# A hybrid attention layer on one core: linear outputs reordered by quadrants, query projections placed earlier, three weight splits moved between engines

### What is the reference?

```python
def forgetting_attention(q, k, v, log_f):            # 8 heads of 64, 1024 positions
    c = jnp.cumsum(log_f, axis=1).transpose(0, 2, 1)
    for i in range(S // Q_BLOCK):                     # query tiles of 128
        s = jnp.einsum('bhqd,bhkd->bhqk', qf[:, :, q0:L], kf[:, :, :L])
        s = s + c[:, :, q0:L, None] - c[:, :, None, :L]
        p = jax.nn.softmax(jnp.where(mask, s, -jnp.inf), axis=-1)
        outs.append(jnp.einsum('bhqk,bhkd->bhqd', p, vf[:, :, :L]))

def gla_chunked(q, k, v, log_a):                      # 4 heads, keys 64, values 128, chunks of 64
    b = jnp.cumsum(to_chunks(log_a), axis=3)
    q_dec, k_inv = qc * jnp.exp(b), kc * jnp.exp(-b)
    att = jnp.where(causal, jnp.einsum('bhncd,bhnsd->bhncs', q_dec, k_inv), 0.0)
    o_intra = jnp.einsum('bhncs,bhnse->bhnce', att, vc)
    kv = jnp.einsum('bhncd,bhnce->bhnde', kc * jnp.exp(b_last - b), vc)
    # s_prev: scan of state = decay * state + kv over the 16 chunks
    return o_intra + jnp.einsum('bhncd,bhnde->bhnce', q_dec, s_prev)

def reference(...):                                   # one layer, x is 1024 x 1024
    x = x + 0.5 * rms_norm(swiglu(rms_norm(x, g1), ...), g2)
    x = x + rms_norm(hybrid_mixer(rms_norm(x, g3), ...), g4)     # both attentions side by side, then w_mix_out
    x = x + rms_norm(memory_cross_attention(rms_norm(x, g5), rms_norm(mem, g6), ...), g7)   # 4 heads, 256 rows
    x = x + 0.5 * rms_norm(swiglu(rms_norm(x, g8), ...), g9)
    return rms_norm(x, g_final)
```

### What was edited?

In the linear attention the four heads' products of a tile come first, then the state matmuls in the order of the four 64 x 64 quadrants of the array; the odd heads' outputs go to free columns of banks 0 and 1 (`og_head`). All of a tile's outputs are issued together, and `gla_first` of the next tile follows them. ScalarE squares the outputs in two instructions and waits for the next tile's `gla_first`. In the forgetting attention the first projection of the next pair's queries goes into pieces at steps 4 to 11 at four places within a step, in place of steps 7 to 11 at one place. Its weight's high half is made at step 1 in place of 3, and its low half by GpSimd in place of VectorE. In the memory attention the low halves of the first two output weights go from VectorE to GpSimd, and later splits are put after some copies. The products and the sums are the same.

```diff
 PLACE_FREE = place_free()
+
+
+QUERY_PIECES = {(4, "values"): (0, 4), (5, "scores"): (4, 7), (5, "turn"): (7, 9), (6, "values"): (9, 11), (7, "turn"): (11, 13),
+                (8, "turns"): (13, 16), (9, "turns"): (16, 19), (10, "turns"): (19, 22), (11, "turns"): (22, 24)}
...
             return 2 if i % 2 else 4
+
+        def og_head(h):
+            return ps[:, h // 2, P:2 * P] if h % 2 else ps[:, 2, tile_of(h // 2)]
...
+            for p in range(PAIRS):
+                n = S_Q + 2 * p + 2
+                pool.wait_ge(d_lo_done, S_0 + n)
+                pool.wait_ge(d_hi_done, S_0 + n + 1)
+                for (lo, src), (hi, _) in zip(split_parts(n, 1), split_parts(n, 0)):
+                    gp.tensor_tensor(lo, src, f32(hi), ALU.subtract).then_inc(d_lo_done, 1)
+
             pool.wait_ge(gv_done, NT)
...
+            pool.wait_ge(d_lo_done, S_0 + S_MO)
+            pool.wait_ge(mq_done, 16)
+            for n in (S_MO, S_MO + 1):
+                pool.wait_ge(d_hi_done, S_0 + n + 1)
+                for (lo, src), (hi, _) in zip(split_parts(n, 1), split_parts(n, 0)):
+                    gp.tensor_tensor(lo, src, f32(hi), ALU.subtract).then_inc(d_lo_done, 1)
             for i in range(NT):
...
                         split_qk(p, a // 2 if p else 1, 1, h)
-                if p < PAIRS and a in (3, 6):
-                    high_s(S_Q + 2 * p + (2 if a == 3 else 3))
+                if p < PAIRS and a in (1, 6):
+                    high_s(S_Q + 2 * p + (2 if a == 1 else 3))
                 if 1 <= g <= FOX_N and FOX_ORDER[(g - 1) % 16][1] >= 4:
...
                 act.wait_ge(og_done, 2 * i + 2)
-                sc.activation(o_tile[i % 2][:, HT:D], ps[:, 2, :], ACT.Square).then_inc(o_sq_done, 1)
+                act.wait_ge(att_done, min(2 * i + 4, 2 * NT))
+                act.wait_ge(kv_done, min(2 * i + 4, 15))
+                squares = o_tile[i % 2][:, HT:D].rearrange("p (g c d) -> p g c d", g=2, c=2)
+                sc.activation(squares[:, :, 0, :], ps[:, 2, 0:2 * P].rearrange("p (g d) -> p g d", g=2), ACT.Square)
+                sc.activation(squares[:, :, 1, :], ps[:, 0:2, P:2 * P], ACT.Square).then_inc(o_sq_done, 1)
...
                                       ACT.Copy).then_inc(m_pt_kept, 1)
-                for n in (S_MO + 4, S_MO + 5):
-                    high_s(n)
+                high_s(S_MO + 4)
                 for t in range(2):
                         high_mo(0)
+                        high_s(S_MO + 5)
                     high_s(S_MO + 6 + t)
...
                 here, nxt = S_Q + 2 * p, S_Q + 2 * p + 2
-                if 7 <= a < 12:
-                    project(nxt, 0, 7, 5 * (a - 7), min(5 * (a - 6), 24))
                 if 12 <= a < 15:
...
+            def next_queries(p, a, ahead_of):
+                piece = QUERY_PIECES.get((a, ahead_of))
+                if p < PAIRS and piece:
+                    project(S_Q + 2 * p + 2, 0, 7, piece[0], piece[1])
+
             def attend_fox(g):
                 behind = a == 4 or a == 0 and p > 0
+                next_queries(p, a, "scores")
                 if not behind and g < FOX_N and g > 0:
                     project_next(p, a)
+                next_queries(p, a, "values")
                 if unit_valued(g) is not None:
                     attend_values(unit_valued(g))
+                next_queries(p, a, "turn")
                 if unit_valued(g - 1) is not None:
                     turn_back(unit_valued(g - 1))
+                next_queries(p, a, "turns")
                 if a > 0 or p == 0:
...
                 else:
-                    pe.wait_ge(att_kept, i)
-                    pe.wait_ge(state_done, 2 * i)
+                    pe.wait_ge(og_done, 2 * i)
                 for g in range(2):
...
-            def gla_out(i, s):
-                if s:
-                    pe.wait_ge(og_done, 2 * i + 1)
-                else:
-                    pe.wait_ge(att_masked, i + 1)
-                    pe.wait_ge(state_done, 2 * i + 1)
-                    wait(pe, o_normed, i)
-                for h in (s, s + 2):
-                    g, rows = h // 2, slice(h % 2 * GLA_C, h % 2 * GLA_C + GLA_C)
-                    last = mm(ps[:, 2, tile_of(h)], att_t[i % 2][:, h, :], S[:, i, 512 + P * h:512 + P * h + P],
-                              start=True, stop=False, skip_group_check=True)
-                    for r in range(2):
-                        n = 2 * i + r
-                        if n > 0:
-                            last = mm(ps[r * GLA_C:(r + 1) * GLA_C, 2, tile_of(h)],
-                                      S[rows, i, QD + P * g + r * GLA_C:QD + P * g + (r + 1) * GLA_C], states[rows, n % 4, g, :],
-                                      start=False, stop=r == 1, skip_group_check=True)
-                last.then_inc(og_done, 1)
+            def gla_out(i):
+                pe.wait_ge(att_masked, i + 1)
+                pe.wait_ge(state_done, min(2 * i + 2, 15))
+                wait(pe, o_normed, i)
+                for h in range(4):
+                    mm(og_head(h), att_t[i % 2][:, h, :], S[:, i, 512 + P * h:512 + P * h + P],
+                       start=h != 2, stop=False, skip_group_check=True)
+                for g in range(2):
+                    for c in range(2):
+                        rows = slice(c * GLA_C, c * GLA_C + GLA_C)
+                        for r in range(2):
+                            n = 2 * i + r
+                            if n > 0:
+                                last = mm(og_head(2 * g + c)[r * GLA_C:(r + 1) * GLA_C, :],
+                                          S[rows, i, QD + P * g + r * GLA_C:QD + P * g + (r + 1) * GLA_C],
+                                          states[rows, n % 4, g, :], start=False, stop=r == 1, skip_group_check=True)
+                        if g:
+                            last.then_inc(og_done, 1)
...
                 gr_tile(i)
-                if i in (1, 4):
-                    gla_first(i // 4)
-                if i in (2, 3):
-                    gla_out(0, i - 2)
+                if i == 1:
+                    gla_first(0)
                 if i in (4, 5):
                     turn_o(0, i - 4)
-                if i in (5, 6):
-                    gla_out(1, i - 5)
+                if i in (2, 5):
+                    gla_out(i // 3)
+                    gla_first(i // 3 + 1)
             for i in range(NT):
-                if i + 2 < NT:
-                    gla_first(i + 2)
                 pe.wait_ge(o_t_lo, 2 * i + 2)
...
                     turn_o(i + 1, 1)
-                if i + 2 < NT:
-                    for s in range(2):
-                        gla_out(i + 2, s)
                 if i > 0:
                     turn(2, i - 1)
+                if i + 2 < NT:
+                    gla_out(i + 2)
+                    if i + 3 < NT:
+                        gla_first(i + 3)
...
                         low_qk(p, a // 2, 1, h)
-                if p < PAIRS and a in (4, 7):
-                    low_s(S_Q + 2 * p + (2 if a == 4 else 3))
+                if p < PAIRS and a == 7:
+                    dve.wait_ge(d_lo_done, S_0 + S_Q + 2 * p + 3)
+                    low_s(S_Q + 2 * p + 3)
...
                     c = slice(HT + P * h, HT + P * h + P)
-                    op = ve.scalar_tensor_tensor(out=t[:, c], in0=ps[:, 2, tile_of(h)], scalar=o_rms[:, i % 2, 8 + h:9 + h],
+                    op = ve.scalar_tensor_tensor(out=t[:, c], in0=og_head(h), scalar=o_rms[:, i % 2, 8 + h:9 + h],
                                                  in1=S[:, i, 1024 + P * h:1024 + P * h + P], op0=ALU.mult, op1=ALU.mult)
...
             def attend_mem(h):
-                if h == MEM_H - 1:
-                    for n in (S_MO, S_MO + 1):
-                        low_s(n)
                 for j in range(0, NT + 2, 2):
...
                         low_pt(h, t)
-                    for n in (S_MO + 2, S_MO + 3):
-                        low_s(n)
+                    dve.wait_ge(d_lo_done, S_0 + S_MO + 2)
+                    low_s(S_MO + 2)
                 for t in range(2):
...
                         if t == 0:
+                            low_s(S_MO + 3)
                             low_mo(0)
```

### What does the profiler show before the change?

How to read it: one execution, slowest core, us unless ns; L and a number is a source line. 1 busy time by engine, 2 the same in 40 slices (tenths; PEclk the granted TensorE clock), 3 DMA queues, 4 the chain that set the end, 5 groups by cost and what they waited for, 6 DMA issues and landing times. The chain is left out here.

```text
span 2177.3 us, 27934 instructions
## 1 busy us (share of the span) xinstructions
PE 2121.5 (97%) x10736; PEld 1757.5 (81%) x10736; DVE 1183.0 (54%) x1353; ACT 880.4 (40%) x1390; POOL 785.5 (36%) x639
## 2 busy tenths in 40 slices
PE   7999999999999999999999999999999999999997
PEld 7888888888888777778777788878888888888885
DVE  7644444458685345553355555354944444446787
ACT  7433333335453544442223344344533333335444
POOL 1764656475461000000231100001275646547365
PEclk9999999999999989999999999999999999999998
DMA  4332333386453001112232341042142323339544
GB/s 145 109 124 97 128 104 116 112 286 221 147 178 108 17 25 31 31 30 68 68 97 69 112 159 49 10 155 88 49 136 97 136 97 116 116 126 330 183 130 174
DMA packets 138310, 249.08 MB, mean 114 GB/s; under 512 B 11393, under 2 KB 76946, under 8 KB 132546
## 3 DMA queue, kind: packets, MB, share of 16 engines
q1 hardware_dynamic: 138178, 247.29, 34.5%
HBM read 182.18 MB, written 62.98 MB: 113 GB/s over the span
## 5 line engine op out<-in xcount | busy, mean ns | idle before, releaser
L1722 PE MATMUL ps<-xc,wg 128*128 128x512 f32 x1176 | 457.7, 389 | 2.7 <-issue 2.7
L1723 PE MATMUL ps<-xc,wg 128*128 128x512 f32 x1176 | 457.5, 389 | 0.0
L1724 PE MATMUL ps<-xc,wg 128*128 128x512 f32 x1176 | 457.5, 389 | 0.0
L2375 DVE TENSOR_TENSOR d_op<-d_raw,d_op 128x1024 fp32r<-128x1024 f32 (+1 forms) x154 | 218.4, 1448 | 111.7 <-ACT d_op L1199 111.1
L1722 PEld LDWEIGHTS ps<-xc,wg 128*128 128x128 f32 x1176 | 220.7, 188 | 49.0 <-issue 3.5
L1724 PEld LDWEIGHTS ps<-xc,wg 128*128 128x128 f32 x1176 | 220.7, 188 | 46.0
L1723 PEld LDWEIGHTS ps<-xc,wg 128*128 128x128 f32 x1176 | 220.7, 188 | 45.7
L1733 PE MATMUL ps<-d_op 128*128 128x512 f32 x616 | 240.0, 390 | 0.2 <-DVE d_op L2375 0.2
L1734 PE MATMUL ps<-d_op 128*128 128x512 f32 x616 | 239.7, 389 | 0.0
L1735 PE MATMUL ps<-d_op 128*128 128x512 f32 x616 | 239.7, 389 | 0.0
L1199 ACT ACTIVATE d_op<-d_raw 128x1024 fp32r<-128x1024 f32 (+1 forms) x154 | 140.5, 936 | 188.2 <-DMA d_raw<-in_w_ff_down 65.9
(11 more groups left out here) (341 smaller groups left out, 4154.8 us busy)
## 6 DMA issues: line engine op xcount, KB each, us to landing
w_raw<-in_w_ff_gate SPq DMA_DIRECT2D x22, 1024.0 KB, 6.6
w_raw<-in_w_ff_up SPq DMA_DIRECT2D x22, 1024.0 KB, 5.2
hid_dram<-hid SPq DMA_DIRECT2D x22, 1024.0 KB, 4.6
sums_dram<-h_sums SPq DMA_DIRECT2D x22, 1024.0 KB, 3.9
d_raw<-in_w_ff_down SPq DMA_DIRECT2D x88, 256.0 KB, 5.2
d_raw<-sums_dram SPq DMA_DIRECT2D x88, 256.0 KB, 3.5
d_raw<-hid_dram SPq DMA_DIRECT2D x66, 256.0 KB, 5.0
raw<-in_w_mix_in SPq DMA_DIRECT2D x24, 512.0 KB, 3.9
```

Source lines behind the costliest of these rows:

```text
L1722: mm(acc, hi, x_hi, start=STARTS[q] and k == 0, stop=False, skip_group_check=True)
L1723: mm(acc, hi, x_lo, start=False, stop=False, skip_group_check=True)
L1724: last = mm(acc, lo, x_hi, start=False, stop=k == 3, skip_group_check=True)
L2375: op = ve.tensor_tensor(lo, src, f32(hi), ALU.subtract)
```

### How long did it take before?

| | before |
|---|---|
| median of three runs | 2178.07 us (2176.09 to 2178.44) |
| the profiled execution: its time, its span | 2178.98 us, 2177.3 us |
| TensorE matmul busy | 2121.5 us (97%) |
| VectorE, ScalarE, GpSimd busy | 1183.0, 880.4, 785.5 us |
| granted TensorE clock, mean | 0.991 |
| granted clock in 765:770, 770:775, 775:780, 780:785 us | 0.69, 0.50, 0.50, 0.95 |

### What happened to the run time?

Run time went down by 0.73%.

The changed kernel takes 2160.96 us, the median of four runs (2159.18 to 2163.31), beside 2177.16 us for the kernel before (2176.09 to 2178.44). The ratio is 0.9927, with a 95% interval of 0.9914 to 0.9940: 16.2 us faster by the medians. The profiled execution took 2163.31 us, with a span of 2161.6 us.

The account below looks back on a forecast made before the run. TensorE, busy for 97% of the span, was taken to set the end. Savings of about 10 us (linear), 4 and 2 us (forgetting waits, clock) and 1.5 us (memory) sum to 17.5 us: 2160.5 us, 8 in 10 within 2150 to 2171.

Parts of the forecast that it names:

- 10 us in the linear attention's outputs: Linear outputs: a saving near 1.7 us a tile, less 0.2 to 0.4, over seven and a half tiles, about 10 us.
- 6 us in the forgetting attention: Forgetting attention: 4 us from matmuls moved into TensorE's waits and one subtraction fewer a pair, plus 2 us of clock.
- 1.5 us in the memory attention: Memory attention: two subtractions fewer on VectorE shorten TensorE's 2.8 us wait for scaled probabilities by about 1.5 us.
- 2 us counted for the clock: First pair of the forgetting attention: 2 us won back of about 6.8 us lost when the clock falls after waits.
- eight product instructions in a row: Linear outputs of a tile: eight 128 x 128 instructions take about 0.86 us, judged from four transposes in 0.43 us.
- 1.3 to 1.5 was forecast: Linear outputs: net saving a tile, from near 1.7 us less 0.2 to 0.4 us for waiting products and less cover.
- the state instructions then go over four quadrants: Linear outputs of a tile: sixteen state instructions over four quadrants take 0.62 us, as those of the state updates do.
- 4 us for matmuls put into waits: Forgetting attention: projection pieces fill TensorE's waits for VectorE's (4.2 us) and ScalarE's (2.2 us) copies; 4 us counted as saved.
- GpSimd's half may come late in the first pair: Forgetting attention, first pair: the first piece may wait for GpSimd's half, so only 2 us of clock loss counted back.
- half clock in the first pair of heads costs 6.8 us: Forgetting attention: after waits in the first pair the clock falls to 0.50; with neighbouring stretches about 6.8 us lost.
- Taking two subtractions from VectorE: Memory attention: two subtractions fewer ahead of VectorE's scaled probabilities give about 1.5 us of TensorE's 2.8 us wait.
- The case on which the prediction saw the time end on the other side: Forgetting attention: GpSimd's halves late in every pair, three more clock losses of 6.8 us, about 2187 us; slower had 0.07.

### Why was the prediction right, and which of its terms were off?

The prediction was 2160.5 us, 17.5 us below the 2178.07 us known then, from three terms: 10 us in the linear attention's outputs, 6 us in the forgetting attention, 1.5 us in the memory attention. The kernel took 2160.96 us, 16.2 us less than the kernel before. The main cause is that two stretches of TensorE's time got shorter, and the chip shows them one by one: with the linear part alone the kernel is 8.8 us faster (2169.14 beside 2177.94 us), with the forgetting part alone 7.6 us (2170.32 us). Their sum, 16.4 us, is the measured 16.2 us. It leaves nothing for the memory part, which was not run alone; but each of the two has an interval of some 3 us to either side, so its 1.5 us could not have been seen in this way.

That the forecast came within 0.5 us is in part luck: 2 us counted for the clock and 1.5 us for the memory attention did not show, the linear part gave 8.8 us for 10, and the waits in the forgetting attention gave 3 us more than was counted; the kernel before took 2177.16 us in the end and not 2178.07.

**Linear outputs: the size was right, the reason half wrong.** The prediction put a tile's outputs at 1.5 us, from eight product instructions in a row (0.86 us) and sixteen state instructions over four quadrants (0.62 us). They take 1.77 us to the next work in place of 3.17: the products about 1.0 us, the state instructions 0.67, and 0.11 us until the next tile's products may start. A steady tile of the output projection went from 16.90 to 15.34 us, 1.56 us less, where 1.3 to 1.5 was forecast (1.40 us of it in the outputs, and 0.16 us in the turn of `h_row`, which no longer follows state matmuls: 0.87 us to the next group in place of 1.03). But the step "the state instructions then go over four quadrants" gave no saving: with neighbours in two quadrants of the same rows, as before the change, they take 0.68 us, and the kernel saves 16.3 us all the same. What saves, as far as the runs show, is that 128 x 128 products and 64 x 64 state matmuls, which alternated four times a tile, now come as one group each; before, each change back to a full-size weight left 0.17 us without a load, and 0.31 us where TensorE also waited for its own results. A wait of that kind now stands at the end of the tile (0.11 us), so it is not the saving. The odd heads' other PSUM banks were not run alone. The Trainium skill, page "TensorEngine Tiling (Array Packing)", section "Key Properties", says that changing the tiling mode drains TensorE; the trace agrees in direction, with 3.17 us for eight groups and 1.77 us for two.

The same part also lost something. The next tile's first products moved ahead, so less work stands between the last gate tile and the first output tile. TensorE waits 3.1 us there in place of 2.1 for the last low weight, and 1.5 us at a turn between gate tiles; both waits appear with the linear part alone. Putting the third tile's products back brings the first to 2.1 us; the cause of the second was not found. These 2.5 us are lost ahead of the output stage: the stage before it is only 0.3 us shorter (102.5 to 102.2 us), though two tiles' outputs are made in it. In the profiled execution the clock then fell to 0.70 and 0.61 of full speed in two stretches of 5 us, about 3.4 us lost as an estimate (5 x 0.30 + 5 x 0.39). So the output stage got 5.5 us shorter in that trace where six steady tiles save 9.4; with the third tile's products put back and a clock of 1.00 it got 8.5 us shorter (151.0 to 142.5 us). This fall of the clock is not the linear part's alone: it came as well, to 0.82, with only a weight's low half moved to GpSimd.

**Forgetting attention: the mechanism was right, the term of the waits too small.** The prediction counted 4 us for matmuls put into waits. In the traces TensorE's waits in this stage fell from 11.5 to 4.5 us, 7 us; the stage went from 249.6 to 239.6 us, and the 3 us beyond the waits go with the clock of these two executions (6.8 and 3.4 us lost, by the 5 us stretches). Three runs separate the two edits: new places alone give 5.8 us, GpSimd's low half alone 1.4 us (interval 0 to 4), both 7.6 us. So the gain is from where independent matmuls stand, mainly, and VectorE's relief is the small part. That GpSimd's half may come late in the first pair was foreseen, and showed as one wait of 0.8 us.

**The clock: the 2 us counted for it did not show.** The prediction took it that half clock in the first pair of heads costs 6.8 us, and that the change gives 2 us of them back. The clock fell there both before (0.69, 0.50, 0.50 in 765 to 780 us) and after (0.75, 0.56, 1.00). But with only the linear part changed, and so the same program up to there, it stayed at 1.00, and the stage took 245.4 us, 4.2 us less and not 6.8. A fall seen in one profile was taken for a property of the kernel; whether it comes differs from execution to execution (it came in six of the eight profiled ones, the variants included). Over whole spans the mean granted clock did not rise: 0.9930 in four executions of the changed kernel, 0.9935 in 24 of the kernel before.

**Memory attention: the mechanism failed.** Taking two subtractions from VectorE was to save 1.5 of 2.8 us of waiting for the scaled probabilities. The wait is 3.0 us after. VectorE did lose the two subtractions (2.35 us) ahead of its work, but what it won was taken back: it now waits 0.75 us for scores from TensorE, and its first scaling in the last head took 1.28 us in place of 0.35, until 0.15 us after GpSimd had ended the two subtractions that it took over. In the two other variants with the memory part it is the same (1.28 and 1.29 us, ending 0.14 and 0.16 us after GpSimd); in the five profiled kernels without it, none of the 32 scalings takes more than 0.36 us. So work that was moved to relieve VectorE held it up by 0.93 us just where TensorE waits for it. The stage got 1.0 us shorter (170.5 to 169.5 us), but it is 169.6 us with the forgetting part alone, where the memory attention is unchanged.

The case on which the prediction saw the time end on the other side, that GpSimd's halves come late in every pair of heads and the clock falls four times, did not happen: there was one wait of 0.8 us and one fall.

### What carries over to other kernels?

Where full-size and quadrant matmuls alternate on TensorE, look at the idle time ahead of the weight loads at each change: issuing each kind as one group was worth 1.4 us of 3.17 a tile here, while the order of the quadrants within a group was worth nothing. Work that is free to move pays where it fills a wait (7 us of waits gone without any matmul less), and can take cover away where it came from (a wait of 2.1 us became 3.1, and 2.1 again when the work was put back): read both places. Before a subtraction goes to GpSimd to relieve VectorE, look at what VectorE does in that time: one scaling was held up by 0.93 us here. Don't book the clock seen in one execution as a loss of the kernel before another execution shows it too.

### What did the runs show of the hardware?

- Sixteen 64 x 64 instructions took 0.67 us in an order through all four quadrants, and 0.68 us in an order that stays in two of them for eight instructions at a time. Why the second is not slower was not found.
- The granted clock of the same stretch of the same program differed between executions: 0.50 at 770 to 775 us before, 1.00 with only later work changed. What TensorE did ahead of that stretch was alike in both: waits of 0.3 to 1.9 us among short groups. In the first output tile it fell behind a wait of 3.1 us in three traces of three, and behind one of 2.1 or 2.2 us in one of five.
- A scaling of 128 x 256 elements on VectorE, from SBUF to SBUF, took 1.28 us in place of 0.35 while GpSimd subtracted, and ended 0.14 to 0.16 us after GpSimd, in all three traces in which the two met. VectorE's copies out of PSUM kept their time beside GpSimd's halves in the forgetting attention (0.69 us for 128 x 512 at 768.25 us, with GpSimd busy from 766.58 to 768.93).
- GpSimd made a low half (128 x 1024) in 2.39 us, VectorE in 1.22 us.
